# Spreading the output weights' loads, and a shared PSUM bank for turned keys and outputs, in a three-stage decoder layer

## What was changed

There are three parts. In stage P's preparation the loads of its weights move from the start of stage G to five places in GpSimd's loop of stage G (after steps 2, 6, 10, 14 and 18), and the load of the attention gate's weights (`wgate`) moves from the start of stage M to its block 2. In stage M SyncE issues the rotary rows of the queries behind the odd heads' key copy instead of right behind their own store, and for blocks after the first the norms and loads of two of the four token tiles come later in the order. In stage G turned keys and turned outputs leave the rotating banks: both lie in bank 7 with the state products, keys of step n+1 and outputs of step n-1 are turned together behind the last projection of window n, and VectorE evicts them in that order, ahead of `norm`.

```diff
--- before.py
+++ after.py
@@ -153,11 +153,11 @@
 
             def normed_beside(b, u):
 
-                return ((u[1],) if u[0] == "V" else ()) if b == 0 else {("S", 0): (0, 1), ("S", 1): (2, 3)}.get(u, ())
+                return ((u[1],) if u[0] == "V" else ()) if b == 0 else {("S", 0): (0, 1), ("N", 3): (2,), ("V", 3): (3,)}.get(u, ())
 
             def loaded_behind(b, u):
 
-                return ((u[1],) if u[0] == "V" else ()) if b == 0 else {("Q", 0): (0, 1), ("Q", 1): (2, 3)}.get(u, ())
+                return ((u[1],) if u[0] == "V" else ()) if b == 0 else {("Q", 0): (0, 1), ("V", 3): (2, 3)}.get(u, ())
 
             PIECES = {"T": 8, "L": 8, "K": 8, "S": 3, "R": 8, "X": 3, "N": 2, "V": 2, "Q": 3}
 
@@ -452,6 +452,10 @@
                             cols = slice(slot(b) * 128, slot(b) * 128 + 512)
                             sp.wait_ge(*proj_cp.at(b, "N", 3))
                             sp.dma_start(out=kT[0:64, 1:8:2, cols], in_=kT[64:128, 0:8:2, cols]).then_inc(*k_odd.mark(b, by=16))
+                            sp.wait_ge(*q_odd.at(b))
+                            for r in range(2):
+                                sp.wait_ge(*q_kept[r].at(b))
+                                sp.dma_start(out=qT[b % 2][64 + 16 * r:80 + 16 * r, :, :], in_=rot[b, r].rearrange("(h i) n -> i h n", h=8)).then_inc(*q_rope.mark(b, by=16))
                             sp.wait_ge(*k_odd.at(b))
                             for r in range(2):
                                 sp.wait_ge(*kr_rot.at(b, r))
@@ -461,10 +465,6 @@
                             for r in range(2):
                                 sp.wait_ge(*q_rot.at(b, r))
                                 sp.dma_start(out=rot[b, r], in_=qr[:, r, :]).then_inc(*q_kept[r].mark(b, by=16))
-                            sp.wait_ge(*q_odd.at(b))
-                            for r in range(2):
-                                sp.wait_ge(*q_kept[r].at(b))
-                                sp.dma_start(out=qT[b % 2][64 + 16 * r:80 + 16 * r, :, :], in_=rot[b, r].rearrange("(h i) n -> i h n", h=8)).then_inc(*q_rope.mark(b, by=16))
                             if b + 1 < 8:
                                 angles(b + 1)
 
@@ -533,10 +533,11 @@
                     pool.dma_start(out=wkr[:], in_=kchunks(w_kr)).then_inc(*w_at["wkr"].mark(0, by=16))
                     pool.dma_start(out=wkk[:], in_=kchunks(w_ukvk)).then_inc(*w_at["wkk"].mark(0, by=16))
                     pool.dma_start(out=wkv[:], in_=kchunks(w_ukvv)).then_inc(*w_at["wkv"].mark(0, by=16))
-                    pool.dma_start(out=wgate[:], in_=wi[:, :, 672:1184]).then_inc(*wG_in[3].mark(0, by=16))
                     for u in FIRST:
                         after(0, u)
                     for b in range(8):
+                        if b == 2:
+                            pool.dma_start(out=wgate[:], in_=wi[:, :, 672:1184]).then_inc(*wG_in[3].mark(0, by=16))
                         if b == 7:
                             pool.wait_ge(*proj_ps.at(7, "V", 3))
                             pool.dma_start(out=wG[:, :, 0:1024], in_=wi[:, :, 1184:2208]).then_inc(*wG_in[0].mark(0, by=16))
@@ -669,11 +670,12 @@
                         elif kind == "V":
                             dve.tensor_copy(out=V[:, slot(b, c), :, 0:3:2, :],
                                             in_=ps[bank[b, u]].rearrange("p (i two d) -> p i two d", two=2, d=64)).then_inc(*proj_cp.mark(b, *u))
-                            for t in normed_beside(b, u):
-                                norm(b + 1, t)
                         else:
                             dst = qT[b % 2] if kind == "Q" else kT[:, :, slot(b) * 128:slot(b) * 128 + 512]
                             dve.tensor_copy(out=dst[:, 2 * c, :], in_=ps[bank[b, u]][:]).then_inc(*proj_cp.mark(b, *u))
+                        if b + 1 < 8 and kind in ("N", "V"):
+                            for t in normed_beside(b, u):
+                                norm(b + 1, t)
 
                     def pair_end(b, i):
                         dve.wait_ge(*pv.at(at_step[b, i, nk(b) - 1]))
@@ -747,6 +749,7 @@
                 Sb = [sb(st_, "Sb%d" % i, [128, 2, 128], BF16) for i in range(2)]
                 st = [sb(st_, "stG%d" % i, [128, 3, 4], F32) for i in range(2)]
                 powg = sb(st_, "powg", [128, 2, 4], F32)
+                outs_turned, keys_turned = ps[7][:, 0:256].bitcast(BF16), ps[7][:, 256:384].bitcast(BF16)
                 warm = sb(st_, "warm", [128, 16], F32)
 
                 w_at = {n: signal("G_in_" + n) for n in ("wP", "wo", "wpg", "wml", "wgl_", "wpl")}
@@ -779,10 +782,6 @@
                     if t:
                         return n - 1
                     return 4 * (u - 2) + 3 if u >= 2 else None
-
-                def turned_early(n):
-
-                    return n <= 28
 
                 def half(h):
                     return slice(128 * (h // 2), 128 * (h // 2) + 128)
@@ -856,7 +855,7 @@
 
                     def turn_k(n):
                         u, t = n // 4, n % 4
-                        tp = ps[take(("k", n), k_tok.at(n))].bitcast(BF16)
+                        tp = keys_turned
                         for p in range(2):
                             ins = pe.transpose(out=tp[:, 128 * p:128 * p + 128], in_=kt[u % 2][:, p, 128 * t:128 * t + 128], identity=ident[:])
                         ins.then_inc(*k_turn.mark(n))
@@ -889,12 +888,20 @@
                         ins.then_inc(*s_ps.mark(n))
 
                     def turn_o(n):
-                        pe.wait_ge(*o_n.at(n))
-                        o = take(("o", n), ub_done.at(n))
-                        tp = ps[o].bitcast(BF16)
+                        tp = outs_turned
                         for h in range(4):
                             ins = pe.transpose(out=tp[:, 128 * h:128 * h + 128], in_=on[n % 2][:, place(h), :], identity=ident[:])
                         ins.then_inc(*o_turn.mark(n))
+
+                    def turns(n):
+
+                        if n > 0:
+                            pe.wait_ge(*o_n.at(n - 1))
+                        hold(7, *([k_tok.at(n + 1)] if n < 31 else []), *([ub_done.at(n - 1)] if n > 0 else []))
+                        if n < 31:
+                            turn_k(n + 1)
+                        if n > 0:
+                            turn_o(n - 1)
 
                     last(pe, "M_prob", "M_h0_in", "M_in_wG3")
                     for c in range(4):
@@ -912,26 +919,21 @@
                                 opening(pe, t, 0)
                             for w in todo[:-1]:
                                 unit(u + (w[0] == "M"), w)
-                            if n >= 0 and not turned_early(n):
-                                turn_k(n)
                             if u:
                                 outputs(n)
                                 if n + 1 < 32:
                                     scores(n + 1)
                                 states(n)
-                                if turned_early(n + 1):
-                                    turn_k(n + 1)
                                 if u == 8:
                                     opening(pe, t, 1)
-                                if n:
-                                    turn_o(n - 1)
                             for w in todo[-1:]:
                                 unit(u + (w[0] == "M"), w)
                             if n == -1:
                                 last(pe, "M_o_cp")
                                 scores(0)
-                                turn_k(0)
-                    turn_o(31)
+                            if n >= -1:
+                                turns(n)
+                    turns(32)
 
                 def sync(sp):
                     def load(u):
@@ -991,12 +993,6 @@
                         pool.tensor_tensor(out=ua[:, i, :], in0=orow[c], in1=den[c], op=ALU.mult).then_inc(*ua_done.mark(m))
 
                     last(pool, *PREPARED)
-                    pool.dma_start(out=wP[:], in_=wi[:, :, 2736:4784]).then_inc(*w_at["wP"].mark(0, by=16))
-                    pool.dma_start(out=wo[:], in_=kchunks(w_out)).then_inc(*w_at["wo"].mark(0, by=16))
-                    pool.dma_start(out=wpg[:], in_=kchunks(w_pg)).then_inc(*w_at["wpg"].mark(0, by=16))
-                    pool.dma_start(out=wml[:], in_=kchunks(w_mla)).then_inc(*w_at["wml"].mark(0, by=16))
-                    pool.dma_start(out=wgl_[:], in_=kchunks(w_gla)).then_inc(*w_at["wgl_"].mark(0, by=16))
-                    pool.dma_start(out=wpl[:], in_=kchunks(w_ple)).then_inc(*w_at["wpl"].mark(0, by=16))
                     last(pool, *STORED)
                     pool.memset(powg[:, 0, :], EPS).then_inc(*powg_set.mark(0))
                     pool.memset(powg[:, 1, :], -0.5).then_inc(*powg_set.mark(1))
@@ -1014,6 +1010,17 @@
                         if u < 7 and t < 2:
                             pair(4 * (u + 1) + 2 * t)
                             pair(4 * (u + 1) + 2 * t + 1)
+                        if n == 2:
```

(35 more changed lines are left out.)

## What the kernel has to compute

```python
proj = rmsnorm(x, norm_in_g) @ w_in          # 1024 -> 4784, split:
cq, ckv, kr, gate_mla, gq, gk, gv, gk_low, gate_gla, merge_a, merge_b = split_in(proj)
# attention, 8 heads, causal: 64 plain + 32 rotary columns for queries and keys
q = rmsnorm(cq, q_norm_g) @ w_uq             # q_nope, rope(q_rope)
kv = rmsnorm(ckv, kv_norm_g) @ w_ukv         # k_nope, v;  k_rope = rope(kr), one for all heads
y_a = (mla_attention(q_nope, q_rope, k_nope, k_rope, v) * silu(gate_mla)) @ w_mla_br
# GLA, 4 heads, a state of 64 x 128 per head with decay exp(log_a)
log_a = log_sigmoid(gk_low @ w_gk_up + b_gk) / 16
o = rmsnorm(gla_chunked(gq, gk, gv, log_a), gla_norm_g)
y_b = (o * silu(gate_gla)) @ w_gla_br
x = x + (sigmoid(merge_a) * y_a + sigmoid(merge_b) * y_b) @ w_out
e = rmsnorm(p @ w_ple, ple_norm_g)
x = x + sigmoid(rmsnorm(x, ple_gate_norm_g) @ w_ple_gate) * e
out = rmsnorm(x, final_norm_g)
```

## The kernel as it stood

| what | value |
|---|---|
| time, median of 3 runs | 1558.63 us (1558.35 to 1560.44) |
| profiled execution: its own time | 1564.21 us |
| its span, slowest core (core 5) | 1562.6 us |
| spans of all cores | 1541.9 to 1562.6 us |
| TensorE busy / VectorE / ScalarE / GpSimd | 86% / 48% / 50% / 27% |
| mean granted TensorE clock of core 5 | 0.959 |
| longest group of TensorE waits before 585 us: DVE hn L614 | 29.2 us in 4, longest 22.0 |
| next one there: DMA kT<-kr | 22.1 us in 5, longest 14.2 |
| loads hu<-raw (L954) from 597 to 692 us, issue to landing | 3.2 / 13.2 / 23.9 us (least, median, most) |
| loads hu<-raw from 700 to 950 us, median to landing | 3.8 to 4.0 us |

### One profiled run, no edit

How to read it: one execution, slowest core, us unless ns; L and a number is a source line. 1 busy time by engine, 2 the same in 40 slices (tenths; PEclk the granted TensorE clock), 3 DMA queues, 4 the chain that set the end, 5 groups by cost and what they waited for, 6 DMA issues and landing times.

```text
span 1562.6 us, 25549 instructions; the slowest of 8 cores (1541.9 to 1562.6 us)
## 1 busy us (share of the span) xinstructions
PE 1351.5 (86%) x7240; PEld 637.4 (41%) x7240; DVE 748.1 (48%) x1023; ACT 786.7 (50%) x1172; POOL 429.5 (27%) x570
## 2 busy tenths in 40 slices
PE   2568889987889996769999978999999999999994
PEld 1134444443444442324444434444444444444442
DVE  4554635346553301235555554455555555555555
ACT  1245577964646793436666642334434444434334
POOL 2211111112111102133333342233333333333322
PEclk9789999998999998889999999999999999999998
DMA  8744525133340728973333334213131313231311
GB/s 158 163 147 125 135 89 143 50 100 131 100 116 28 144 68 169 199 172 109 109 109 109 95 110 144 93 58 112 58 112 58 112 59 123 70 116 59 100 31 55
DMA packets 65572, 165.45 MB, mean 106 GB/s; under 512 B 8719, under 2 KB 28448, under 8 KB 62240
## 3 DMA queue, kind: packets, MB, share of 16 engines
q1 hardware_dynamic: 44544, 127.04, 26.6%
q0 software_dynamic: 20896, 36.78, 12.1%
HBM read 124.41 MB, written 53.08 MB: 114 GB/s over the span
## 4 chain that ended last, share of the span: by engine, by line
PE 66%; DMA 9%; issue 7%; DVE 7%; ACT 6%; POOL 2%; SPq 2%; DVEq 0%; ACTq 0%; POOLq 0%
PE ps L1297 14%; PE ps L1304 7%; PE ps L1419 7%; PE ps L1445 6%; PE ps L406 5%; PE ps L387 5%; PE ps L841 5%; PE ps L303 5%; DMA hu<-raw 4%; PE ps L822 3%; DMA kT<-kr 2%; PE ps L347 2%; PE ps L1436 2%; ACT pT L591 2%; DMA kT<-kT 1%
## 5 line engine op out<-in xcount | busy, mean ns | idle before, releaser
L591 ACT ACTIVATE pT<-ps 128x1024 bf16<-128x1024 f32 (+1 forms) x320 | 277.0, 893 | 180.5 <-PE ps L390 113.6
L387 PE MATMUL ps<-qT,kT 96*128 96x512 bf16 (+3 forms) x640 | 183.2, 355 | 31.4 <-DMA kT<-kr 22.1
L406 PE MATMUL ps<-pT,V 128*128 128x512 bf16 (+3 forms) x640 | 170.9, 356 | 6.6 <-DVE oc L683 6.5
L841 PE MATMUL ps<-hTG,wreg 128*128 128x512 bf16 x512 | 123.5, 397 | 27.7 <-ACT vs L1047 12.5
L1297 PE MATMUL ps<-hu,wP 128*128 128x512 bf16 x512 | 122.2, 382 | 2.3 <-issue 1.8
L1297 PE MATMUL ps<-wreg,wP 128*128 128x512 bf16 x512 | 120.9, 379 | 0.0
L1445 PE MATMUL ps<-wpg,x1nT 128*128 128x512 bf16 x512 | 115.7, 379 | 3.0 <-ACT x1nT L1595 3.0
L1323 ACT ACTIVATE sa<-ps 128x512 bf16<-128x512 f32 x112 | 66.3, 592 | 91.7 <-DVE t L1330 50.1
L303 PE MATMUL ps<-hT,wreg 128*128 128x512 bf16 x384 | 101.7, 392 | 9.1 <-DVE hT L637 9.1
L387 PEld LDWEIGHTS ps<-qT,kT 96*128 96x128 bf16 x640 | 62.9, 99 | 114.3 <-issue 76.3
L1527 POOL TENSOR_TENSOR stP<-stP,powc 128x1 f32<-128x1 f32 x64 | 32.5, 507 | 223.6 <-ACT junkP L1609 205.3
(11 more groups left out here) (184 smaller groups left out, 2417.3 us busy)
## 6 DMA issues: line engine op xcount, KB each, us to landing
raw<-oc POOLq DMA_DIRECT2D x32, 512.0 KB, 4.2
xtP<-x SPq DMA_DIRECT2D x28, 512.0 KB, 4.9
out<-xtP SPq DMA_DIRECT2D x28, 512.0 KB, 2.9
xt<-x SPq DMA_DIRECT2D x16, 512.0 KB, 5.6
hTG<-x SPq DMA_DIRECT2D x16, 512.0 KB, 5.6
hu<-hT SPq DMA_DIRECT2D x8, 1024.0 KB, 5.1
hTG<-hu SPq DMA_DIRECT2D x8, 1024.0 KB, 7.2
hu<-raw SPq DMA_DIRECT2D x32, 256.0 KB, 4.5
```

Of the source, the lines that this page charges most:

```text
L387: ins = pe.matmul(ps[o][:, c0:512], lhsT=kT[0:96, 2 * i + hh, T * 128:(T + 1) * 128], rhs=qT[b % 2][0:96, 2 * i + hh, c0:512], start=True, ...
L406: ins = pe.matmul(ps[o][:, c0:512], lhsT=V[:, T, i, hh:hh + 2, :].rearrange("p a d -> p (a d)"), rhs=pT[f % 4][:, hh, c0:512], start=j == ...
L591: act.activation(out=pT[f % 4][:, :, c0:512], in_=big[:, score_bank(f):score_bank(f) + 2, c0:512], func=AF.Exp, scale=SCALE).then_inc(*pro ...
L841: ins = pe.matmul(ps[o][:], lhsT=wG[:, k, col:col + 128], rhs=hT[:, k, :], start=k == 0, stop=k == 7)
```

## Measured

Run time stayed within half a per cent, down by 0.41%.

| | before | changed |
|---|---|---|
| time, median of the 16 runs of each, on the same chips | 1560.14 us | 1553.11 us |
| ratio to before, 95% interval | | 0.9959 (0.9945 to 0.9973) |
| profiled execution: time / span of the slowest core | 1564.21 / 1562.6 us | 1550.25 / 1548.7 us (core 6) |
| stage M: start of the first gate product of stage G, median of 8 cores (range) | 584.1 us (578.4 to 588.2) | 608.9 us (601.5 to 612.6) |
| stage G: from there to the first product of stage P (stage P starts while the last steps of the recurrence still run) | 325.9 us (324.4 to 335.7) | 296.7 us (290.7 to 303.3) |

The change made the kernel faster by 0.4%, some 6 us (every ratio, and every count of cores further down, is over undisturbed runs only, those in which neither half of the chip is held at a lower clock throughout).

A forecast was written before the change was run, and what follows sets the result against it. TensorE was taken to be held up by late loads at the hand-over to the GLA stage and by rotating banks within it. 24 + 4 - 6 + 10 = 32 us gained, so 1527 us, between 1510 and 1543.

The forecast's parts named there:

- The loads of stage P's weights: Hand-over to the GLA stage: spreading the 22 MB of output weights over five places gains 24 + 4 - 6 us.
- 34.3 us of waits at the start of the GLA stage: TensorE's waits for ScalarE, 585 to 705 us: 12.5, 12.1 and 9.7 us; 24 us to be gained.
- 4 us for the clock: Around the hand-over to the GLA stage: about 4 us more gained because less work runs at half clock.
- 6 us back for the bursts: GLA stage: each spread burst of weights still fills the DMA queues, so 6 us of the gain is given back.
- 10 us that were to remain: Start of the GLA stage: attention-output loads keep their own round trip, so some 10 of 34.3 us of waits stay.
- The 45 us given for that burst: GLA stage: the first burst, 8.4 MB at 190 GB/s or so, fills the queues for some 45 us.
- The shared bank: GLA stage: turned keys and outputs leave the rotating banks; about 10 of 13.9 us of waits should go.
- The chain that the prediction feared: GLA stage: state update, turn, eviction, next state product chained in one bank, 1.5 us in 32 steps; slower at all 0.07.
- The 1575 us given for it: Whole kernel: time if the shared-bank chain costs 1.5 us per step and bursts leave loads late; slower at all 0.07.
- I count zero: Attention stage: earlier key copy shortens some of 22.1 us of rotary-key waits, queries' copy and two tile loads come later; net zero.

## Looking back

### Why the prediction was right in stage G and wrong on the whole

**Main cause.** The change was forecast to save 32 us and saved about 6 (ratio 0.9959). The GLA stage did save 29 us, from 325.9 to 296.7 us in the median of the cores. The attention stage gave 25 us of it back, ending at 608.9 instead of 584.1 us. It did so because SyncE now issued the copy of the queries' rotary rows behind the eight angle copies of the next block. With this copy alone put back in its place the kernel took 1530.1 us, ratio 0.9775, and the attention stage ended at 586.3 us; with the copy left and only the angle copies moved behind it and the keys' rotary rows, 1528.4 us, ratio 0.9766, and the stage ended at 582.1 us.

**The loads of stage P's weights: right in kind, too large.** The prediction took 24 us of the 34.3 us of waits at the start of the GLA stage, 4 us for the clock and gave 6 us back for the bursts, 22 us in all. With the six loads spread in the kernel before, and nothing else changed, the GLA stage was 17 us shorter. What made the term large is the core on which it was read. The 34.3 us are those of the slowest core, whose GLA stage was 335.7 us long, where the others' median was about 326; on the other seven the same three waits summed to 26.9 to 29.9 us. Two further misses nearly cancel, which is luck: of the 10 us that were to remain at the start of the stage about 2 us did, and the first burst makes one wait of 13.3 us at its end (7.0 to 13.7 us on the eight cores), where 6 us were set aside for all bursts. The 45 us given for that burst are luck too: 8.4 MB is its size in DRAM, and 190 GB/s is a rate that the profile counts in bytes as they arrive, 4 MB for this load beside other traffic; it took 42.4 us. The time of a kernel on eight cores is that of the slowest core of each run, and what one core had more than the others in one execution is not there to be won.

**The shared bank: right.** With turned keys and outputs out of the rotating banks, 10 of 13.9 us of waits were to go. The waits for rotating banks became 3.0 us for the state update, and the GLA stage is 12 us shorter than with the spread alone (297 against 309 us). The chain that the prediction feared as the way to be slower (state update, turn, eviction, next state product in one bank, 1.5 us in each of 32 steps) shows as waits of at most 0.8 us, 4.4 us in all on core 6: a projection's eight matmuls lie between the state product and the turn. The 1575 us given for it are 1527 plus these 48 us, which keeps the gain of the loads; with the loads as late as before, as its own condition says, the sum is nearer 1597 us.

**"I count zero" for the attention stage: the step that failed.** The prediction saw that the queries' copy would come later and that the odd heads' key copy would come earlier, and set the two off against each other. Neither half was priced, and the trace of the kernel before had both prices. At the end of block 1 on core 6 SyncE issued the queries' copy at 188.1 us, the eight angle copies from 189.7 to 194.7 us and the key copy at 194.8 us, directly behind them. So the edit could bring the key copy forward only by the 2 us of the queries' copy and the wait ahead of it (to 192.7 us), and it put the queries' copy behind 5 us of angle copies (to 193.5 us). In the kernel before that copy landed 3.7 to 4.1 us after its issue, by about 193 us, and block 2 began at 194.6 us: it had not 2 us to spare, and was put back by 5.4. Its waits were 3.9, 9.1, 3.2, 3.5 and 1.4 us at five block starts, 21.1 us on the slowest core, where the waits for the keys' rows were 7 us shorter than on the slowest core before.

**Beside the waits, the clock.** The sum of TensorE's waits from 100 to 580 us rose by about 15 us, the stage by 25; the prediction had no term for the clock there. The granted clock over this stretch fell from between 0.95 and 0.97 to between 0.92 and 0.94, and came back with the queries' copy put back. Behind the 9.1 us wait the first 4 us of work ran at 0.50. The Trainium skill, "TensorE: Matmul & The Clock Gate", Part 1 (The HAM clock gate), says that the array's default state is the throttled one and that activity releases it. By that rule a stop costs its own length and then work at half speed, and the trace agrees (0.50 from 204 to 208 us, 0.94 from 208 to 212 us). How much of the 10 us is the clock and how much the shifted order of work was not measured apart.

**The gate's weights in block 2**, which the prediction's sum did not mention, made the longest of those waits, 9.1 us, since GpSimd issued them 6 us ahead of the late copy. Put back alone they gave 2 us by the medians and 8 us by the ratios (1551.3 us, ratio 0.9910), and block 2's wait fell to 1.2 us; with the copy in its old place and the weights in block 2 one wait of 3.8 us was theirs. They are no loss on the whole, though: with all three edits of the attention stage put back the kernel took 1541.7 us, 12 us more than with the queries' copy alone put back. The difference lies in cores at a mean granted clock of 0.952 or less, 10 of 24 against 1 of 32 (the other cores' spans are alike, 1522.1 and 1520.5 us in the median); why the clock is lower there stays open, and so does whether the gate's weights or the norms keep it up. The Trainium skill, "DMA: Bandwidth & Descriptors", section "Issuing engines are not separate DMA queues", says that DMAs begun by ScalarE, SyncE or GpSimd run on the same 16 DMA engines and interleave. The trace agrees: SyncE's copy took 9.9 us to land beside GpSimd's load, at a DMA share of 0.98, where such a copy had taken 3.2 us in the median. The later norms and tile loads are not the cause: put back alone, they left the kernel at 1557.0 us, a ratio of 0.9971 (0.9929 to 1.0014).

### What to carry to other kernels

When a DMA moves behind others in one engine's program, price it: take the time at which it was issued, the time at which its reader starts, and the issuing time of all that now stands ahead of it; here eight small copies were 5 us of SyncE's time, with less than 2 us to spare. Taking something out of an engine's way brings what follows it forward by no more than its own length, here 2 us, while the engine's other issuing still stands ahead. A change in several parts is summed stage by stage, on the median core as well as the slowest, and "the two set each other off" is no term of a sum.

### What the runs showed of the hardware

Beside a load of 2 MB (1 MB as it arrives) from GpSimd two SyncE copies of 128 KB landed after 9.9 us, where the same copies took 3.7 to 4.1 us in the kernel before. A load of 8.4 MB (4 MB as it arrives) kept the DMA share at 1.01 to 1.02 for 30 us and brought the landing of 128 KB loads to 17.0 us at most, but TensorE stopped only at its end (2.0 us busy of 15). In one execution of the kernel with all three edits of the attention stage put back, four cores ran that stage 13 to 18 us longer than the other four, at a mean granted clock of 0.946 to 0.949 against 0.961 to 0.964, with waits that were no longer. From 150 to 200 us TensorE was busy 45.3 us on one of them at a clock of 0.79, and 43.2 us on one of the others at 0.93. Such cores (0.952 or less) are 82 of 272 in the kernels that load the attention gate's weights at the start and 8 of 120 in the experiments that load them in block 2; none of the runs says why.
